# The last tile and the final norm of a two-layer trunk, done in two halves of the tokens

**Profile.** The page is one execution under the profiler, slowest core; times in us unless marked ns, Lnnn a source line. Parts: engine busy times, 40 slices in busy tenths (PEclk is TensorE's granted clock), DMA queues, the critical chain, the costliest instruction groups (busy, mean ns, idle before and its releaser), DMA issues.

```text
span 2086.4 us, 35707 instructions
## 1 busy us (share of the span) xinstructions
PE 2055.1 (98%) x14844; PEld 1938.5 (93%) x14844; DVE 1063.9 (51%) x1667; ACT 727.4 (35%) x915; POOL 231.2 (11%) x238
## 2 busy tenths in 40 slices
PE   6999999999999999999999999999999999999997
PEld 3869989999998999999988898999999899999996
DVE  5615566674436444444464355667634553435353
ACT  4124444665223222222231344456632321212122
POOL 0001120000041010101320011100001310101014
PEclk9999999999999999999999999999999999999998
DMA  8523242222262232323622314322222522222222
GB/s 350 182 71 107 94 158 90 79 81 81 81 243 100 85 118 82 122 81 122 230 78 68 111 57 147 124 84 82 85 80 93 212 81 82 87 85 82 81 81 102
DMA packets 78920, 232.61 MB, mean 111 GB/s; under 512 B 7360, under 2 KB 27840, under 8 KB 78528
## 3 DMA queue, kind: packets, MB, share of 16 engines
q1 hardware_dynamic: 56304, 204.86, 28.2%
q10 hardware_dynamic: 22480, 25.78, 3.8%
HBM read 218.52 MB, written 12.09 MB: 111 GB/s over the span
## 4 chain that ended last, share of the span: by engine, by line
PE 97%; DVE 2%; DMA 1%; ACT 0%; SPq 0%; issue 0%; DVEq 0%; POOL 0%
PE acc L1208 81%; PE acc L1360 4%; PE misc L1291 2%; PE misc L1479 1%; PE acc L1261 1%; DMA first_raw<-ada_in 1%; PE misc L1440 1%; PE misc L1369 1%; PE acc L1269 1%; PE misc L1413 1%; PE misc L1416 1%; DVE tmp L791 1%; PE misc L1302 0%; PE misc L1415 0%; DVE h_lo L777 0%; PE misc L1433 0%
## 5 line engine op out<-in xcount | busy, mean ns | idle before, releaser
L393 ACT ACTIVATE weight_h<-raw 128x1024 fp32r<-128x1024 f32 x288 | 305.1, 1060 | 1092.0 <-PE acc L1208 989.4
L1208 PE MATMUL acc<-h_hi,weight_h 128*128 128x288 f32 x2688 | 583.0, 298 | 0.0
L1208 PE MATMUL acc<-h_hi,weight_l 128*128 128x288 f32 x2688 | 575.2, 296 | 0.0
L1208 PE MATMUL acc<-h_lo,weight_h 128*128 128x288 f32 x2688 | 574.9, 295 | 0.0
L749 DVE TENSOR_TENSOR weight_l<-raw,weight_h 128x1024 fp32r<-128x1024 f32 x288 | 400.0, 1389 | 260.4 <-ACT weight_h L393 259.7
L1208 PEld LDWEIGHTS acc<-h_hi,weight_h 128*128 128x128 f32 x2688 | 433.2, 189 | 10.3 <-issue 6.5
L1208 PEld LDWEIGHTS acc<-h_lo,weight_h 128*128 128x128 f32 x2688 | 432.7, 189 | 0.0
L1208 PEld LDWEIGHTS acc<-h_hi,weight_l 128*128 128x128 f32 x2688 | 432.7, 189 | 0.0
L1208 PE MATMUL acc<-b_hi,weight_l 128*128 128x288 f32 x1536 | 328.9, 296 | 0.0
L1208 PE MATMUL acc<-b_hi,weight_h 128*128 128x288 f32 x1536 | 328.9, 296 | 0.0
L1208 PE MATMUL acc<-b_lo,weight_h 128*128 128x288 f32 x1280 | 274.1, 296 | 0.0
(11 more groups left out here) (209 smaller groups left out, 1860.3 us busy)
## 6 DMA issues: line engine op xcount, KB each, us to landing
raw<-stream SPq DMA_DIRECT2D x290, 512.0 KB, 3.5
ada_raw<-ada_in SPq DMA_DIRECT2D x48, 512.0 KB, 6.2
first_raw<-ada_in SPq DMA_DIRECT2D x36, 512.0 KB, 14.7
s_s<-state_in ACTq DMA_DIRECT2D x8, 1024.0 KB, 6.9
ret_s_out<-s_s ACTq DMA_DIRECT2D x8, 1024.0 KB, 4.5
two_raw<-ada_in SPq DMA_DIRECT2D x12, 512.0 KB, 11.3
x<-x_in ACTq DMA_DIRECT2D x1, 2304.0 KB, 13.3
wrg<-wrg_in ACTq DMA_DIRECT2D x18, 128.0 KB, 3.0
```

Source lines behind the costliest of these rows:

```text
L393: A(weight_h[:, j % 2, :], raw[:, (j + 2) % 4, :], ACT.Copy).then_inc(h_split, 1)
L1208: last = M(acc[j % 2][:, half, 0:HALF], w, r[:, k, half * HALF:(half + 1) * HALF], start=(k == 0 and n == 0), stop=(k == KT - 1 and n == 2))
```

**Old kernel.**

| | us |
|---|---|
| median of 3 runs (lowest, highest) | 2089.01 (2088.53, 2089.17) |
| the profiled execution's own time | 2088.21 |
| its span in the trace | 2086.4 |
| TensorE matmuls busy (share of the span) | 2055.1 (98%) |
| VectorE busy | 1063.9 (51%) |
| ScalarE busy | 727.4 (35%) |
| GpSimd busy | 231.2 (11%) |

**Task.**

```python
def rmsnorm(x, g):
    xf = x.astype(jnp.float32)
    y = xf * lax.rsqrt(jnp.mean(xf * xf, axis=-1, keepdims=True) + NORM_EPS)
    return (y * g.astype(jnp.float32)).astype(x.dtype)
...
    for l in range(DEPTH):
        ...
        x = x + gt1 * mix
        h2 = rmsnorm(x, norm2_g[l]) * (1.0 + sc2) + sh2
        x = x + gt2 * (jnp.square(jax.nn.relu(h2 @ w_mlp1[l])) @ w_mlp2[l])
    y = rmsnorm(x, final_g)
```

**Patch.** Row tile 7 of the last product is computed for the first 288 tokens (24 matmuls) and then for the other 288. The mean of the first half is put into the second half's matmuls, after 12 of 24. Each half has its own add, square, root, reciprocal, spread and products. For the mean, the root and the reciprocal a half is laid as four strips of 72 tokens on four groups of 32 partitions, so that these work on 72 columns; the constant that spreads a reciprocal root now picks a row of each group of 32 with a weight of 0.5, which the last norm undoes by taking the root of a quarter of the mean. The products go to a buffer ordered by half, in place of the one that they overwrote, and a store takes two row tiles of one half. GpSimd multiplies five row tiles of the first half, VectorE three of the first and eight of the second. The stores of two small outputs move ahead of the last layer's MLP, two splits of weights that no tile uses are dropped, and VectorE's loop over the second MLP product is unrolled.

```diff
@@ -49,6 +49,8 @@
 ADA_MLP = 12
 NORM_SHIFT = [ADA_ORDER.index(pair) + 1 for pair in ((0, 0), (0, 3), (1, 0), (1, 3))]
 NB_S = DB * DS
+STRIPS = 4
+PART = HALF // STRIPS
 PAD = DEC_W - 1
 STRIP = PAD + SEQ + DB * (PAD + DS)
 TAPS = STRIP - PAD
@@ -183,6 +185,8 @@
         grs = place("grs", [128, 2])
         eps_n = place("eps_n", [128, 1])
         eps_g = place("eps_g", [128, 1])
+        eps_q = place("eps_q", [128, 1])
+        y_half = place("y_half", [128, 2, KT, HALF], F32, offs["mix"])
 
         def cst(name, rows=128):
             a, b = _off[name]
...
@@ -273,6 +278,22 @@
         def to_samples(rows):
 
             return rows[:, :, 1:GROUPS].rearrange("p k (a b) -> p k a b", a=2).unsqueeze(4).to_broadcast([128, KT, 2, DB // 2, DS])
+
+        def half_cols(h):
+
+            return slice(h * HALF, (h + 1) * HALF)
+
+        def last_std(h):
+
+            return qk[:, 2, 2 * h * PART:(2 * h + 1) * PART]
+
+        def last_rstd(h):
+
+            return qk[:, 2, (2 * h + 1) * PART:(2 * h + 2) * PART]
+
+        def strips_of_half(tile):
+
+            return tile.rearrange("p (q c) -> p q c", q=STRIPS)
 
         def column(tile, m):
 
...
@@ -357,9 +378,12 @@
                                 load_ada(ADA_JOINT[2], ADA_JOINT[2] - 1)
                 else:
                     load_range(lay, AT_MLP, LAYER_TILES - AT_MLP)
-            for m in range(0, KT, 2):
-                sp.wait_ge(y_done if m < 6 else y_rest, m + 1 if m < 6 else m - 5)
-                sp.dma_start(y_out[:, m, :], tmp[:, m, :]).then_inc(stored, 16)
+            for h, m in ((0, 0), (0, 2), (0, 4), (1, 2), (1, 6)):
+                if h or m < 4:
+                    sp.wait_ge(y_done, 3 + m + 2 if h else min(m + 2, 3))
+                if not h and m:
+                    sp.wait_ge(y_rest, m - 1)
+                sp.dma_start(y_out[:, h, m:m + 2, :], y_half[:, h, m:m + 2, :]).then_inc(stored, 16)
 
 
         @block.scalar
...
@@ -657,6 +681,11 @@
                     if lay == 0 and qt % 2 and t == 4:
                         ada_sum_out((ADA_MLP + qt) // 2)
 
+                if lay == DEPTH - 1:
+                    act.wait_ge(y_ready, DEPTH * 8 + 1)
+                    act.wait_ge(conv_kept, DEPTH * 8 + 1)
+                    act.dma_start(lru_out, lru_c[:]).then_inc(stored, 16)
+                    act.dma_start(conv_out, conv_c[:]).then_inc(stored, 16)
                 for qt in range(QUARTERS):
                     for m in range(8):
                         split_h(lay, AT_MLP, qt * 4, m)
...
@@ -666,7 +695,8 @@
                     if qt == QUARTERS - 1 and lay == 0:
                         act.wait_ge(scales_ready, 2 * lay + 3)
                     for m in range(8):
-                        split_h(lay, AT_MLP + 8, qt * 4, m)
+                        if m < 6 or qt < QUARTERS - 1 or lay == 0:
+                            split_h(lay, AT_MLP + 8, qt * 4, m)
                         ada_in_mlp(qt, 8 + m)
                         if qt == QUARTERS - 1 and m:
                             act.wait_ge(x_mlp, lay * 32 + qt * 8 + m + 1)
...
@@ -676,20 +706,39 @@
                                 A(tmp[:, m - 1, :], x[:, m - 1, :], ACT.Identity, scale=fg[:, m - 1:m]).then_inc(scaled, 1)
                             if m == 5:
                                 load_root_table()
-                act.wait_ge(x_mlp, lay * 32 + 32 + 1)
-
-            square_last(2 * DEPTH)
-            A(tmp[:, KT - 1, :], x[:, KT - 1, :], ACT.Identity, scale=fg[:, KT - 1:KT]).then_inc(scaled, 1)
-            norm_std(2 * DEPTH)
-            act.wait_ge(spread, 2 * DEPTH + 1)
-            A(qk[:, 1, :].rearrange("p (a b) -> p a b", a=2), misc[:, 0:2, 0:HALF], ACT.Copy).then_inc(spread_kept, 1)
-            act.wait_ge(y_ready, DEPTH * 8 + 1)
-            act.wait_ge(conv_kept, DEPTH * 8 + 1)
-            act.dma_start(lru_out, lru_c[:]).then_inc(stored, 16)
-            act.dma_start(conv_out, conv_c[:]).then_inc(stored, 16)
-            for m in range(1, KT, 2):
-                act.wait_ge(y_done if m < 6 else y_rest, m + 1 if m < 6 else m - 5)
-                act.dma_start(y_out[:, m, :], tmp[:, m, :]).then_inc(stored, 16)
+                if lay == 0:
+                    act.wait_ge(x_mlp, lay * 32 + 32 + 1)
+
+            def last_square(h):
+
+                act.wait_ge(x_last, h + 1)
+                act.wait_ge(squares_ready, 2 * DEPTH + 1)
+                A(qk[:, 1, half_cols(h)], x[:, KT - 1, half_cols(h)], ACT.Square).then_inc(act_squares, 1)
+
+            def last_scale(h):
+
+                A(tmp[:, KT - 1, half_cols(h)], x[:, KT - 1, half_cols(h)], ACT.Identity, scale=fg[:, KT - 1:KT]).then_inc(scaled, 1)
+
+            def last_root(h):
+
+                act.wait_ge(mean_ready, 2 * DEPTH + h + 1)
+                A(last_std(h), acc[0][:, h, 0:PART], ACT.Sqrt, bias=eps_q[:], scale=0.25).then_inc(std_ready, 1)
+
+            def keep_spread():
+
+                act.wait_ge(spread, 2 * DEPTH + 1)
+                A(strips_of_half(qk[:, 3, 0:HALF]), misc[:, :, 0:PART], ACT.Copy).then_inc(spread_kept, 1)
+
+            last_square(0)
+            last_scale(0)
+            last_root(0)
+            keep_spread()
+            last_square(1)
+            last_root(1)
+            last_scale(1)
+            for h, m, ready, count in ((1, 0, y_done, 5), (0, 6, y_rest, 5), (1, 4, y_done, 9)):
+                act.wait_ge(ready, count)
+                act.dma_start(y_out[:, h, m:m + 2, :], y_half[:, h, m:m + 2, :]).then_inc(stored, 16)
             act.wait_ge(stored, 16 * (2 + KT))
             for j in range(2):
                 act.wait_ge(wrg_loaded[j], 16 * (DEPTH * KT // 2 + 1))
...
@@ -1077,19 +1127,53 @@
                     if qt == QUARTERS - 1 and lay == 0:
                         dve.wait_ge(ada_ready, ADA_ORDER.index((1, 1)) + 1 + 2)
                         gains(lay + 1, scale1, 1, S_G1)
-                    with dve.Fori(0, 2) as i:
-                        for j in range(4):
-                            done(lay, AT_MLP + 8, qt * 4 + i, j)
-                            dve.wait_ge(ada_ready, ADA_ORDER.index((lay, 5)) + 1 + 2)
-                            gated_add(j, i * 4 + j, 5 * KT, lambda: copied(lay, AT_MLP + 8, qt * 4 + i, j), x_mlp,
-                                      lay * 32 + qt * 8 + i * 4 + max(j - 1, 0))
-                            split_l(lay, AT_MLP + 8, qt * 4 + i, j)
-
-            root(2 * DEPTH)
-            dve.wait_ge(spread_kept, 1)
-            for m in range(6):
-                dve.wait_ge(scaled, 2 * DEPTH * KT + m + 1)
-                V.tensor_tensor(halves(tmp[:, m, :]), halves(tmp[:, m, :]), misc[:, 0:2, 0:HALF], ALU.mult).then_inc(y_done, 1)
+                    dve.wait_ge(ada_ready, ADA_ORDER.index((lay, 5)) + 1 + 2)
+                    ends = lay == DEPTH - 1 and qt == QUARTERS - 1
+                    for m in range(7 if ends else 8):
+                        done(lay, AT_MLP + 8, qt * 4, m)
+                        gated_add(m % 4, m, 5 * KT, lambda: copied(lay, AT_MLP + 8, qt * 4, m), x_mlp, lay * 32 + qt * 8 + m // 4 * 4 + max(m % 4 - 1, 0))
+                        if not ends or m < 6:
+                            split_l(lay, AT_MLP + 8, qt * 4, m)
+
+            def last_add(h):
+
+                m = KT - 1
+                if h == 0:
+                    dve.wait_ge(x_mlp, DEPTH * 32 - 1 + 1)
+                    dve.wait_ge(half_done, 1)
+                else:
+                    dve.wait_ge(tile_done, DEPTH * LAYER_TILES)
+                at = half_cols(h).start
+                a, gs = acc[1][:, h, 0:HALF], ada[:, 5 * KT + m, 1 + h * DB // 2:1 + (h + 1) * DB // 2].unsqueeze(2).to_broadcast([128, DB // 2, DS])
+                ts = x_part[:, 0, h * HALF_S:(h + 1) * HALF_S]
+                V.scalar_tensor_tensor(x[:, m, at:at + HALF_P], a[:, 0:HALF_P], ada[:, 5 * KT + m, 0:1], x[:, m, at:at + HALF_P], ALU.mult, ALU.add)
+                V.tensor_tensor(ts.rearrange("p (b t) -> p b t", t=DS), a[:, HALF_P:HALF].rearrange("p (b t) -> p b t", t=DS), gs, ALU.mult).then_inc(last_chain, 1)
+                dve.wait_ge(last_chain, h + 1)
+                xs = x[:, m, at + HALF_P:at + HALF]
+                V.tensor_tensor(xs, xs, ts, ALU.add).then_inc(x_last, 1)
+
+            def last_reciprocal(h):
+
+                dve.wait_ge(std_ready, 2 * DEPTH + h + 1)
+                V.reciprocal(last_rstd(h), last_std(h)).then_inc(rstd_ready, 1)
+
+            def last_product(h, m):
+
+                if h:
+                    dve.wait_ge(spread, 2 * DEPTH + 2)
+                else:
+                    dve.wait_ge(spread_kept, 1)
+                dve.wait_ge(scaled, 2 * DEPTH * KT + (m + 1 if m < KT - 1 else KT + h))
+                V.tensor_tensor(strips_of_half(y_half[:, h, m, :]), strips_of_half(tmp[:, m, half_cols(h)]), misc[:, :, h * PART:(h + 1) * PART], ALU.mult).then_inc(y_done, 1)
+
+            last_add(0)
+            last_reciprocal(0)
+            last_add(1)
```

(61 more changed lines are left out.)

**After the run.** About level: a run takes 0.29% less time than it did.

| | before | after |
|---|---|---|
| median of 9 runs, us (lowest, highest) | 2089.17 (2088.53, 2091.19) | 2082.82 (2082.34, 2084.97) |
| span of the profiled execution, us | 2086.4 | 2080.8 |
| end of row tile 6's last matmul, us in the span | 2063.7 | 2064.0 |
| first product starts, us | 2077.76 | 2071.84 |
| from row tile 6's last matmul to the end, us | 22.7 | 16.8 |

The kernel became faster: the ratio is 0.9971, with a 95% interval of 0.9962 to 0.9979, which is 4.4 to 7.9 us of 2089.

What follows compares the result with a forecast made beforehand. TensorE bounds the kernel until 2070.11 us, then a serial norm tail and 6.1 us of stores. The first product 5.0 us earlier, less 0.3 for supply gaps, gives 4.7 us off: 2084.3 us, range 2083.0 to 2085.8.

Steps and rivals of the forecast that it cites:

- taken 4.7 us off: Whole kernel: first product, and so the stores, 5.0 us earlier, less 0.3 for gaps in the supply.
- the end follows the stores' start: Kernel end: moves as the first store moves, if later stores keep up; the stores take 6.1 us before and after.
- TensorE ends later but the kernel sooner: Last tile: TensorE ends near 2071.3 us against 2070.11, yet the first product comes 5.0 us earlier.
- The stall: TensorE in half 1's matmuls: waits about 1.2 us for half 0's mean, which sits after 12 of 24 matmuls.
- GpSimd's sum of squares: Ahead of half 0's square: the sum over the other tiles ends at 2068.95 us, and the square may start only then.
- The handover of 0.35 us: Between half 1's last matmul and its add: 0.35 us to hand over.
- the first product at 2072.7: Start of the products: about 2072.7 us against 2077.76, 5.0 us earlier.
- a shorter add: Half 1's add behind the last matmuls: forecast at some 0.9 us, with spread and copy running beside it.
- half 0's stores cover half 1's chain: Stores at the end: half 1's chain and eight products end near 2078.3 us, covered by half 0's stores nearly without a gap.
- the 0.3: Stores at the end: 0.3 us taken off the 5.0 us gain for gaps in the supply.
- The way to a slower kernel: Small fp32 mean and spread matmuls, waits and idle DMA between halves cost more: end about 2090 us; chance of slower 0.03.
- half of 1.26: Spread of one half in the norm chain: half of the 1.26 us row, run beside half 1's add.

**Why the prediction had the direction right and the size short.**

The main cause of the gain is that the final norm, and with it the stores, begin earlier behind the last matmuls. Half 0 are the first 288 tokens, half 1 the other 288, and the tail is the time from row tile 6's last matmul to the end of the span: 22.7 us in the kernel before, 16.8 in the kernel after, 5.9 less. The stores take the DMA some 6.2 us either way, so the end goes by their start. The parts of the gain, each read from one profiled execution:

- Half 0's add, square, mean, root and reciprocal run under half 1's matmuls: 2.4 us. With the last tile's matmuls back in the old order the tail was 19.2 us.
- Norm, products and stores behind the matmuls go by halves: 1.1 us, from 20.3 to 19.2.
- The side parts (four strips, dropped splits, early small stores, the unrolled loop): 2.4 us. With these alone, and no halves, the tail was 20.3 us. On the chain this is mostly a reciprocal of 1.06 us in place of 1.96, a spread of 0.59 in place of 1.28, and an add that starts 0.03 us after the matmuls in place of 0.34. No run took the side parts one by one from the kernel before.

The forecast had taken 4.7 us off, and the tail lost 5.9. These 1.2 us are most of the 1.5 by which the median beat the forecast; the rest lies within what the body ahead of the tail wanders. Point by point:

- That the end follows the stores' start was right. The first product came 5.92 us earlier (2071.84 against 2077.76); the span ended 5.6 us earlier, the medians 6.35 apart, with an interval of 4.4 to 7.9.
- That TensorE ends later but the kernel sooner was right: the matmuls ended at 2070.95 us, 0.84 later, of which 0.29 is a later start of row tile 7.
- The stall is the step that failed most: it was mis-sized. The prediction took GpSimd's sum of squares to end at 2068.95 us, from a square of 2.00 us, and put 1.2 us of stall into TensorE. But that 2.00 was measured beside a weight split on VectorE (a subtraction of 128x1024 that nothing uses), and the change drops this split. The square took 1.15 us, the sum ended at 2067.99, before half 0's add (2068.07), and the mean held half 1's matmuls up by only 0.5 to 0.6 us (the next two started at 2069.08 and 2069.32, where a spacing of 0.13 behind 2068.47 gives 2068.60 and 2068.73). With the split put back the square took 2.04 us, the mean held the matmuls up by 1.2 us as forecast, and the tail was 17.4 us: in that run VectorE's subtraction ended at 2066.61 + 1.23 = 2067.84, and GpSimd's square 1.0 us later, at 2068.84. The Trainium skill, "SBUF — State Buffer", section "SBUF: two separate sides", says that a VectorE operation with two SBUF inputs and a GpSimd operation that reads SBUF share a pair of ports, which the one that starts first holds for its whole instruction while the other waits. The trace agrees.
- The handover of 0.35 us from matmuls to add was mis-sized. It was read from the add inside VectorE's loop. In the kernel after, and in each kernel with that loop unrolled, the add followed within 0.03 to 0.1 us. No run changed the loop alone, so that the loop is the cause is inferred.
- Counted from row tile 6's last matmul, the forecast had the first product at 2072.7 - 2063.71 = 8.99 us, and it came at 7.84, 1.15 earlier. The stall (0.55 against 1.2), the handover (0.03 against 0.35) and a shorter add (2070.98 to 2071.78, 0.8 against 0.9) make up 1.07 of it.
- That half 0's stores cover half 1's chain nearly without a gap came near in size, 0.2 us of gap against 0.3 taken off, but the 0.3 had no working behind it, so that is in part luck. The forecast left out GpSimd's five products of half 0: the last ended at 2075.70 us, and the store that waited for it came behind half 1's first one, so it covered nothing of that chain and there was no cover to spare. With half 1's reciprocal doubled, half 1's first product came 0.37 us later, the gap grew from 0.2 to 0.6 us and the tail by 0.4 us.
- The way to a slower kernel, by small matmuls that cost much more than their rows, did not come: in the kernel after a half's mean took 0.38 to 0.39 us on the chain, against some 0.3 in the forecast, for which it named no row, and a spread 0.46 to 0.59, against half of 1.26.

**What to carry to other kernels.**

A serial tail of norm and stores behind a long matmul stage can be shortened by giving its first part to the last matmuls: order the last tile so that one half is done early, and run that half's chain under the other (2.4 us here). The side parts, most of them smaller operations on that chain, were worth as much, so look at both. When a change drops an operation, ask which others ran beside it: a duration read next to the dropped one is not the duration after. Where a store stream ends the kernel, check both its first store and its later supply, from every engine that feeds it: here 0.2 us of supply was lacking, and a further delay of 0.37 us in half 1's chain went into the end.

**What the runs showed of the hardware that was not expected.**

GpSimd and VectorE held each other up both ways. With the split put back, VectorE's small add (128x32) took 1.03 us in place of 0.19: it started at 2069.36, while GpSimd's add ran (2068.92 + 1.43 = 2070.35), and ended at 2070.39. The eleven products on VectorE, with one input in PSUM, took 445 to 455 ns, beside GpSimd's five products or alone.

The body wandered by 2 us between profiled executions (row tile 6's last matmul at 2063.7 to 2065.8), as much as the effects studied, so differences of a tail are read from a point just ahead of it. Most of this had arisen ahead of 300 us (the same 48 matmuls start at 298.00 us in the kernel after and at 299.59 with the side parts alone); its cause stays open.
